# A scatter that adds: expert rows summed in a table in DRAM that starts from the normed rows

### Which function is being tuned?

```python
def decoder_layer(x, ...):
    mix, st = token_mixer(x, ...)
    x = layer_norm(ALPHA * x + mix, ln1_g, ln1_b)
    x = layer_norm(ALPHA * x + hier_moe(x, *moe_params), ln2_g, ln2_b)
    return x, st

def hier_moe(x, router_g, router_g_b, router_e, router_e_b, w_gate, w_up, w_down):
    ...
    top_w, top_i = lax.top_k(jax.nn.softmax(el_sel, axis=-1), TOP_K)      # TOP_K = 2
    top_w = top_w / jnp.sum(top_w, axis=-1, keepdims=True) * g_w
    expert_id = g_idx[..., None] * EXPERTS_PER_GROUP + top_i
    comb = jnp.sum(jax.nn.one_hot(expert_id, N_EXPERTS, dtype=jnp.float32) * top_w[..., None], axis=-2)
    h = jax.nn.silu(jnp.einsum('btd,edf->btef', x, w_gate)) * jnp.einsum('btd,edf->btef', x, w_up)
    h = h * comb.astype(x.dtype)[..., None]
    return jnp.einsum('btef,efd->btd', h, w_down)
```

### Which lines change?

`y_rows` becomes a table of one row per token and 128 spare rows. Behind the first norm SyncE's queue stores the normed rows to it. The scatter adds its rows to the table in the transfer (`compute_op=ALU.add`); a place without a row now has an index of its own among the spare rows, so that all 128 rows of every tile are sent. As two scatters may add to the same row, each waits until the one before has landed. The weights of the pairs are divided by ALPHA, and the second norm's epsilon by its square, so that the sum of the table normed is the same as before. One row per token is read back, and the two passes of VectorE that summed are gone.

```diff
@@ -184,9 +186,9 @@
                                            (k.more_e[:], [[-P, NE]], (NE - 1) * P, 0), (k.wrow[:], [[0, 1]], 0, 1),
                                            (k.iota_p[:], [[1, P]], 0, 0), (k.iota_t[:], [[1, TILES]], 0, 0),
                                            (k.meta[:, :, :, 0], [[0, 2], [P, 5]], -LOST, 1),
-                                           (k.meta[:, :, :, 1], [[N, 2], [P, 5]], -LOST, 1)):
+                                           (k.spare[:], [[0, 1]], N, 1)):
                 pool.iota(t, pattern, base=base, channel_multiplier=step, allow_small_or_imprecise_dtypes=True).then_inc(k.s_set, 1)
-            pool.wait_ge(k.s_set, 22)
+            pool.wait_ge(k.s_set, 23)
 
         @block.tensor
         def _(pe):
@@ -1234,10 +1236,10 @@
     v.scalar_tensor_tensor(k.rn[0:r, i, 1:2], k.mv[0:r, i, 0:1], -1.0, k.rn[0:r, i, 0:1], ALU.mult, ALU.mult).then_inc(s.rs, 1)
 
 
-def norm_root(act, nc, k, s, i, r):
+def norm_root(act, nc, k, s, i, r, eps=0):
 
     act.wait_ge(s.mv, i + 1)
-    nc.scalar.activation(k.rn[0:r, i, 0:1], k.mv[0:r, i, 1:2], ACT.Sqrt, bias=k.eps[0:r, 0:1]).then_inc(s.sd, 1)
+    nc.scalar.activation(k.rn[0:r, i, 0:1], k.mv[0:r, i, 1:2], ACT.Sqrt, bias=k.eps[0:r, eps:eps + 1]).then_inc(s.sd, 1)
 
 
 def norm_apply(act, nc, k, s, i, r):
@@ -1283,7 +1285,9 @@
             sp.wait_ge(k.m_wo, 5)
             gate_up(1)
             gate_up(2)
-            sp.wait_ge(n1.x, 5)
+            for i, (c, r) in enumerate(TOKENS):
+                sp.wait_ge(n1.x, i + 1)
+                sp.dma_start(k.y_rows[c:c + r], k.x1[0:r, i, :]).then_inc(k.m_set, 16)
             for n, name in enumerate(("ln2_g", "ln2_b")):
                 sp.dma_start(k.lnp[:, n, :], d[name][one].broadcast_to([P, D])).then_inc(k.m_ln2, 16)
             for e in range(3, U):
@@ -1294,8 +1298,7 @@
             sp.wait_ge(k.y_out[0], 16 * (M // 2))
             sp.wait_ge(k.y_out[1], 16 * (M // 2))
             for i, (c, r) in enumerate(TOKENS):
-                for n in range(2):
-                    sp.dma_start(k.pairs[0:r, i, n, :], k.y_rows[n * N + c:n * N + c + r]).then_inc(k.m_rows[i], 16)
+                sp.dma_start(k.x1[0:r, i, :], k.y_rows[c:c + r]).then_inc(k.m_rows[i], 16)
             for i, (c, r) in enumerate(TOKENS):
                 sp.wait_ge(n2.x, i + 1)
                 sp.dma_start(k.x_rows[c:c + r], k.x1[0:r, i, :]).then_inc(n2.st, 16)
@@ -1314,7 +1317,10 @@
 
             def scatter(t):
                 at = bass.IndirectOffsetOnAxis(ap=k.ids[:, t, 1:2], axis=0)
-                pool.indirect_dma_start(k.y_rows, at, k.out[:, t % 2, :], None, bounds_check=2 * N - 1, oob_is_err=False).then_inc(k.y_out[t % 2], 16)
+                if t >= 1:
+                    pool.wait_ge(k.y_out[(t - 1) % 2], 16 * ((t - 1) // 2 + 1))
+                pool.indirect_dma_start(k.y_rows, at, k.out[:, t % 2, :], None, bounds_check=N + P - 1, oob_is_err=True,
+                                        compute_op=ALU.add).then_inc(k.y_out[t % 2], 16)
 
             def chosen_weights(t):
                 gu, dn = weights(t)
@@ -1323,7 +1329,8 @@
                     pool.indirect_dma_start(dst, None, table, at).then_inc(k.o_in[t % 3][w], 16)
 
             pool.wait_ge(n1.st, 16 * 5)
-            pool.wait_ge(k.m_ids, 1)
+            pool.wait_ge(k.m_set, 16 * 5)
+            pool.wait_ge(k.m_ids, 2)
             gather(0)
             gather(1)
             pool.wait_ge(k.m_wid, 1)
@@ -1532,7 +1539,7 @@
                 t.then_inc(n2.c, 1)
 
             for i in range(5):
-                norm_root(act, nc, k, n2, i, TOKENS[i][1])
+                norm_root(act, nc, k, n2, i, TOKENS[i][1], 2)
                 if i >= 1:
                     norm_apply(act, nc, k, n2, i - 1, TOKENS[i - 1][1])
                 if i >= 2:
@@ -1613,11 +1620,11 @@
             step(v.tensor_reduce(k.gw[:], k.ge[:], AX.X, ALU.add))
             step(v.reciprocal(k.gw[:], k.gw[:]))
             dve.wait_ge(k.m_ra, 2)
-            step(v.tensor_scalar(b1, k.e2[:], 1.0, None, ALU.add))
+            step(v.tensor_scalar(b1, k.e2[:], 1.0, ALPHA, ALU.add, ALU.mult))
             step(v.reciprocal(b1, b1))
             step(v.tensor_tensor(b1, b1, k.gw[:], ALU.mult))
             step(v.tensor_tensor(b2, b1, k.e2[:], ALU.mult))
-            ch.step(v.tensor_copy(k.meta[:, :, :, 2], k.b12[:]))
+            ch.step(v.tensor_copy(k.meta[:, :, :, 1], k.b12[:]))
 
             dve.wait_ge(k.m_pos, 1)
             pos = ps[:, 7, 0:5 * NE].rearrange("p (i e) -> p i e", e=NE)
@@ -1651,9 +1658,10 @@
             step(v.tensor_tensor(k.cmp[:], k.iota_u[:, :, None].broadcast_to([P, MORE, NE]), a[:, None, 8:8 + NE].broadcast_to([P, MORE, NE]), ALU.is_ge))
             step(v.tensor_reduce(k.which[:], k.cmp[:], AX.X, ALU.add))
             dve.wait_ge(k.m_back, 1)
-            back = ps[:, 6, 128:128 + 3 * M].rearrange("p (c t) -> p c t", c=3)
-            v.tensor_scalar(k.ids.rearrange("p t c -> p c t"), back[:, 0:2, :], float(LOST), None, ALU.add).then_inc(k.m_ids, 1)
-            step(v.tensor_copy(k.wt[:], back[:, 2, :]))
+            back = ps[:, 6, 128:128 + 2 * M].rearrange("p (c t) -> p c t", c=2)
+            v.tensor_scalar(k.ids[:, :, 0], back[:, 0, :], float(LOST), None, ALU.add).then_inc(k.m_ids, 1)
+            v.tensor_scalar(k.ids[:, :, 1], back[:, 0, :], float(LOST), k.spare[:, 0:1], ALU.add, ALU.min).then_inc(k.m_ids, 1)
+            step(v.tensor_copy(k.wt[:], back[:, 1, :]))
             step(v.tensor_scalar(k.which[:], k.which[:], float(NE - 1), float(P), ALU.min, ALU.mult))
             v.tensor_scalar(k.wids[:], k.which[:], k.wrow[:, 0:1], None, ALU.add).then_inc(k.m_wid, 1)
 
@@ -1686,10 +1694,7 @@
             keep_out(M - 1)
 
             for i, (c, r) in enumerate(TOKENS):
-                dve.wait_ge(k.m_rows[i], 32)
-                x = k.x1[0:r, i, :]
-                step(v.scalar_tensor_tensor(x, x, ALPHA, k.pairs[0:r, i, 0, :], ALU.mult, ALU.add))
-                step(v.tensor_tensor(x, x, k.pairs[0:r, i, 1, :], ALU.add))
+                dve.wait_ge(k.m_rows[i], 16)
                 norm_stats(dve, v, k, ch, n2, i, r)
                 if i >= 1:
                     norm_shift(dve, v, k, ch, n2, i - 1, TOKENS[i - 1][1])
@@ -1883,11 +1887,11 @@
         k.iota_p, k.iota_t, k.bits = sb("iota_p", [P, P]), sb("iota_t", [P, TILES]), sb("bits", [P, 2], I32)
         k.sloti, k.tile_i = sb("sloti", [P, 2, 5], I32), sb("tile_i", [P, 2, 5], I32)
         k.wids, k.ids = sb("wids", [P, MORE], I32), sb("ids", [P, TILES, 2], I32)
-        k.meta = sb("meta", [P, 2, 5, 3])
+        k.meta, k.spare = sb("meta", [P, 2, 5, 2]), sb("spare", [P, 1])
 
         k.x_rows = nc.dram_tensor("x_rows", [N, D], F32, kind="Internal").ap()
         k.x1_rows = nc.dram_tensor("x1_rows", [N, D], F32, kind="Internal").ap()
-        k.y_rows = nc.dram_tensor("y_rows", [2 * N, D], F32, kind="Internal").ap()
+        k.y_rows = nc.dram_tensor("y_rows", [N + P, D], F32, kind="Internal").ap()
         k.gate_table = d["exp_w_gate"].rearrange("l e (p k) n -> (l e p) (k n)", k=KD)
         k.up_table = d["exp_w_up"].rearrange("l e (p k) n -> (l e p) (k n)", k=KD)
         k.down_table = d["exp_w_down"].rearrange("l e (p j) n -> (l e p) (j n)", j=2)
```

More of the change, by code:

```diff
@@ L159, in _ @@
                               k.d["x_sample"][4 * h:4 * h + 4].rearrange("b t d -> (b t) d")).then_inc(k.s_rows, 16)
-            act.wait_ge(k.s_set, 9)
+            act.wait_ge(k.s_set, 10)
             act.dma_start(k.rotrep[NOPE:HEADK, :], k.d["c_rotrep"]).then_inc(k.s_const, 16)
@@ L174, in _ @@
             pool.wait_ge(k.s_set, 8)
+            pool.memset(k.eps[:, 2:3], LN_EPS / ALPHA ** 2).then_inc(k.s_set, 1)
+            pool.wait_ge(k.s_set, 9)
             pool.memset(k.rotrep[:], 0.0).then_inc(k.s_set, 1)
             for n, t in enumerate((k.wuqn, k.wuqr)):
-                pool.wait_ge(k.s_set, 9 + n)
+                pool.wait_ge(k.s_set, 10 + n)
                 pool.memset(t[QL - P:P, 1], 0.0).then_inc(k.s_set, 1)
-            pool.wait_ge(k.s_set, 11)
+            pool.wait_ge(k.s_set, 12)
             pool.memset(k.valid[0:32, 4:5], 1.0).then_inc(k.s_set, 1)
@@ L1404, in _ @@
                 for i, (c, r) in enumerate(TOKENS):
-                    t = m.matmul(ps[:, 6, 128:128 + 3 * M], k.here[0:r, n, i, :], k.sent[0:r, n, i].rearrange("p c t -> p (c t)"),
+                    t = m.matmul(ps[:, 6, 128:128 + 2 * M], k.here[0:r, n, i, :], k.sent[0:r, n, i].rearrange("p c t -> p (c t)"),
                                  start=(n == 0 and i == 0), stop=(n == 1 and i == 4))
@@ L1643, in _ @@
             step(v.tensor_tensor(k.into[:], k.iota_t[:, None, :].broadcast_to([P, 10, TILES]), tile[:, :, None].broadcast_to([P, 10, TILES]), ALU.is_equal))
-            ch.step(v.tensor_tensor(k.sent.rearrange("p n i c t -> p (n i) c t"), k.into[:, :, None, :].broadcast_to([P, 10, 3, TILES]),
```

(9 more changed lines are left out.)

### Where does the old version spend its time?

The page is one execution under the profiler, slowest core; times in us unless marked ns, Lnnn a source line. Parts: engine busy times, 40 slices in busy tenths (PEclk is TensorE's granted clock), DMA queues, the critical chain, the costliest instruction groups (busy, mean ns, idle before and its releaser), DMA issues. The chain is left out here.

```text
span 2300.2 us, 24157 instructions
## 1 busy us (share of the span) xinstructions
PE 2010.5 (87%) x9330; PEld 1378.4 (60%) x9330; DVE 693.1 (30%) x1413; ACT 439.3 (19%) x874; POOL 359.3 (16%) x376
## 2 busy tenths in 40 slices
PE   4998898999999799999269888989999996999981
PEld 3776665888884444444158766668888644444431
DVE  1675453111113411111518644511111133111114
ACT  0124342000001111111410353410000011111113
POOL 0013061000000011133500312500000000112324
PEclk9997998999999799999579989999999996999995
DMA  8213054222224248776380221632222422788753
GB/s 242 37 48 98 1 175 133 74 69 74 74 92 167 113 182 313 307 283 221 117 172 0 84 62 47 184 101 74 74 69 87 143 97 110 268 310 303 253 190 122
DMA packets 162374, 320.28 MB, mean 139 GB/s; under 512 B 56938, under 2 KB 118984, under 8 KB 143720
## 3 DMA queue, kind: packets, MB, share of 16 engines
q1 hardware_dynamic: 100990, 199.16, 25.3%
q0 software_dynamic: 34272, 114.61, 14.5%
q10 hardware_dynamic: 26986, 4.84, 1.4%
HBM read 316.01 MB, written 40.10 MB: 155 GB/s over the span
## 5 line engine op out<-in xcount | busy, mean ns | idle before, releaser
L1165 PE MATMUL ps<-xT,space 128*128 128x272 f32 x2048 | 483.4, 395 | 11.9 <-DMA space<-in_w_in 11.9
L1165 PEld LDWEIGHTS ps<-xT,space 128*128 128x128 f32 x2048 | 391.8, 191 | 92.6 <-issue 12.0
L1432 PE MATMUL ps<-space 128*128 128x512 f32 x768 | 341.3, 598 | 0.0
L1432 PEld LDWEIGHTS ps<-space 128*128 128x128 f32 x768 | 144.2, 193 | 162.9 <-issue 162.9
L389 PE MATMUL ps<-xT,space 128*128 128x272 f32 (+1 forms) x960 | 224.9, 398 | 2.7 <-ACT space L322 2.7
L389 PEld LDWEIGHTS ps<-xT,space 128*128 128x128 f32 (+1 forms) x960 | 183.5, 192 | 43.6 <-ACT space L322 3.5
L1456 PE MATMUL ps<-space 128*128 128x512 f32 x384 | 172.8, 593 | 1.8 <-DVE space L1673 1.8
L1178 PE MATMUL ps<-space 128*128 128x272 f32 x640 | 157.1, 393 | 0.0
L1208 DVE TENSOR_TENSOR space<-space,ps 128x544 f32<-128x544 f32 x48 | 34.6, 721 | 404.4 <-PE ps L1178 404.4
L1667 DVE SCALAR_TENSOR_TENSOR space<-space,ps 128x256 f32<-128x256 f32 x48 | 31.9, 664 | 403.3 <-ACT space L1521 403.3
L1195 ACT ACTIVATE space<-ps 128x544 f32<-128x544 f32 x64 | 39.9, 624 | 586.3 <-PE ps L1165 586.3
(11 more groups left out here) (335 smaller groups left out, 2097.8 us busy)
## 6 DMA issues: line engine op xcount, KB each, us to landing
space<-in_w_in SPq DMA_DIRECT2D x44, 1024.0 KB, 5.5
space<-in_exp_w_gate SPq DMA_DIRECT2D x32, 1024.0 KB, 4.8
space<-in_exp_w_up SPq DMA_DIRECT2D x32, 1024.0 KB, 7.8
space<-in_exp_w_down SPq DMA_DIRECT2D x32, 1024.0 KB, 11.0
space<-in_w_o SPq DMA_DIRECT2D x8, 1024.0 KB, 5.9
space<-y_rows SPq DMA_DIRECT2D x16, 512.0 KB, 6.5
space<-in_p_attn SPq DMA_DIRECT2D x8, 512.0 KB, 6.4
space<-x_rows SPq DMA_DIRECT2D x8, 512.0 KB, 7.6
```

The lines of the kernel that those rows point to most:

```text
L1165: t = m.matmul(ps[:, 4 * (n % 2) + h, 0:HN], w[:, f, mi * P:(mi + 1) * P], k.xT[:, f, h, :], start=(f == 0), stop=(f == KD - 1))
L1432: i = m.matmul(ps[:, 6 + t % 2, :], k.xgT[:, t % 2, f, :], gu[:, f], start=(f == 0), stop=(f == KD - 1))
```

### What were the times without the change?

| | |
|---|---|
| time, median of 3 | 2301.09 us |
| profiled execution: time, span | 2302.01 us, 2300.2 us |
| granted TensorE clock, mean | 0.932 |
| TensorE matmul busy, whole span | 2010.5 us (87%) |
| expert loop of the first layer, 900 to 1000 us: TensorE busy, DMA share, GB/s | 97.38 us, 0.79, 303 |
| after it, 1100 to 1145 us: TensorE, VectorE, ScalarE, GpSimd busy | 8.94, 29.02, 21.63, 25.32 us |
| second norm of the first layer, a tile's mean: VectorE L1691, L1692 | 1206 ns, 2039 ns |
| second norm, a tile's mean: GpSimd L1346, L1348 | 2719 ns, 2700 ns |
| HBM read, written | 316.01 MB, 40.10 MB |

### What happened to the run time?

Change in run time: +1.7%.

With the change the kernel takes 2344.11 us (median of 9 runs, 2337.19 to 2355.32) against 2305.57 us before (median of 10): ratio 1.0171, 95% interval 1.0149 to 1.0193. It is slower by about 39 us. The profiled execution has a span of 2341.4 us, 41.2 us more than that of before, and a mean granted clock of 0.926.

What follows compares the result with a forecast made beforehand. In the loop it took TensorE as busy 97.38 of 100 us, gathers without slack and DMA engines nearly full. 2301 plus 48 us for the 32 full turns, the norm counted even, gave 2350 us, range 2285 to 2440.

Steps and rivals of the forecast that it cites:

- What a row costs: Expert loop, each scatter: all 128 rows sent and old rows fetched, 0.74 MB more, about 1.9 us of a turn.
- Where it lands: Expert loop: the next tile's gathered rows have no slack; transposes' weight load waits 18 times in one layer, 18.7 us.
- nearly full: DMA engines beside the expert loop: 311 GB/s on average, software queue 13.3% and weights' queue 67.9% of engines' time.
- 1.5 us for each of the 32 full turns, nothing for the last eight of a layer: Expert loops of both layers: 1.5 us lost per full turn, 48 us; nothing for each layer's eight end turns.
- The wait of each scatter for the one before: Expert loop: landing, 8.8 us before, comes close to the 11.9 us turn; a late scatter holds up the gather behind.
- The second norm: Behind each loop: 7 to 9 us won; against it, last scatter to first load grows from 2.2 to about 9; even.
- The other side: Whole kernel: add costs little more and is hidden, only tails count, 5 to 8 us a layer; about 2288 us; faster 0.23.

### Why the forecast of a slower kernel was right, and what in it was not

The change made the kernel slower, 2344.11 against 2305.57 us (ratio 1.0171). The main cause is that adding, and the rows of empty places, cost the DMA engines time just ahead of the gather that TensorE waits for. With plain writes and the empty places skipped, and all else of the change kept, the kernel took 2280.24 us; adding alone brought it to 2310.88, the empty places alone to 2305.27, both to 2344.11. The two costs, 31 and 25 us, and what they do together make up 64 us; the rest of the change is a gain of 24 us.

The profiled executions say where the times went, both layers together. A loop is taken from the start of the first gate and up group to the last copy out of PSUM, the gap from there to the first work on the rows that are read back:

| scatters | loops, us | TensorE idle ahead of the transposes, whole launch, us | gaps, us | all the rest, us |
|---|---|---|---|---|
| before the change | 580.6 | 32.2 | 17.3 | 1702.3 |
| plain, empty places skipped | 582.4 | 33.9 | 15.1 | 1684.1 |
| plain, all rows | 598.1 | 49.3 | 17.6 | 1682.6 |
| adding, empty places skipped | 614.0 | 52.9 | 16.5 | 1681.8 |
| adding, all rows (the change) | 629.6 | 67.3 | 27.8 | 1684.0 |

In the loops the two costs simply add up: 32 us for the add and 16 us for the empty places, whichever comes first. Most of it is TensorE waiting for the gathered rows. In the gaps they don't: only the scatters that add all 128 rows cost there, 10 to 11 us. The rest, with the norm in it, is 18 to 21 us shorter in all four.

**What a row costs (the forecast: 0.74 MB more a scatter, some 1.9 us of a turn).** The mechanism held, and in size it was close. The software queue's share of the 16 engines' time, multiplied by the span, was 333 us with plain writes and skipped places (14.6% of 2281.6), 358 us with adding (15.5% of 2312.3), 386 us with all rows plain (16.8% of 2298.3) and 454 us with both (19.4% of 2341.4). All rows are 6144 in a launch, those that hold something 2176. So a written row of 4 KB costs (386 - 333) / 3968 = 13 ns of all 16 engines, and adding costs 11 to 12 ns more, (358 - 333) / 2176 and (454 - 386) / 6144: an added row is 1.8 to 1.9 times a written one. The change costs 121 us over 48 turns, 2.5 us a turn, about a third more than the forecast's 1.9. The Trainium skill says in "DMA: Bandwidth & Descriptors", section "SDMA does more than copy", that the engines have units for such sums inline with the data. No run here shows the units; the runs show that the sum has its price in the engines' time.

**Where it lands (the forecast: the gather has no slack).** Right. A gather goes out behind the scatter and behind 3 MB of weights on the other queue. It landed 9.6 us after its issue before, 10.3 us with adding scatters and skipped places. Before, TensorE waited for it 32.2 us over the launch, after 67.3. With the gather issued ahead of the scatter, and all rows still added, the full turns took 11.4 us and TensorE never stood in 145 us, at a DMA share of 0.98. So in the full turns the loss isn't a lack of DMA time in total, but the order in one burst. The forecast called the engines nearly full; at 0.80 before the change they had room.

**1.5 us for each of the 32 full turns, nothing for the last eight of a layer (the forecast's term, 48 us).** The sum came out, its parts did not. The loops lost 49 us, 28 of them in the full turns of the two layers (17 and 11) and 21 in the last eights (14 and 7), which the forecast left out. From its fourth turn on a full turn grew by 1.3 us in the first layer (11.99 to 13.3) and by 0.9 in the second (12.04 to 12.9), and a last one by 1.5 us (11.9 to 13.4) and by 0.9 (12.7 to 13.6). Their tiles are nearly empty, so before they scattered next to nothing, and now 128 rows each; with the empty places skipped they took 12.2 and 13.2 us. The full turns are the reverse: skipping won at most 0.2 us there, dropping the add 0.9 in the first layer.

**The wait of each scatter for the one before (the forecast let it hold up the gather).** Wrong. With a place for every row and no wait the kernel took 2348.17 us, and the full turns of the first layer 13.3 us, as with it. A scatter lands after 11.1 us, and the next is due 13.3 us after it. The landing of the one before did end the wait ahead of 10 of the 48 scatters, but what that cost shows only behind the loops, where without it the gap to the norm was 2.2 us shorter.

**What the forecast didn't have: the clock.** Behind a stall of 2.28 us ahead of the transposes the granted clock was 0.57 for 4 us, mostly the 1.2 GHz level, and the next 16 multiplications took 8.73 us and not 7.03. In five of twelve full turns of the first layer they took 7.9 to 8.7 us, each behind a stall of 2.05 to 2.43 us. These five alone hold 7 of the 16 us by which the twelve turns grew. Over the launch it is 11.3 us in the gate and up group (352.6 against 341.3) and 2.7 in the transposes, over a quarter of the 49 us. It comes with the add: the group took 352.6 us also with the empty places skipped, and 341.2 to 341.4 with plain writes. The forecast reached nearly the same sum with waiting alone, which is luck.

**The second norm (the forecast: even, 7 to 9 us won and as much given back).** The gain was under-sized. Behind the first layer's loop, 9.9 us were won in the norm (40.1 to 30.2 us): GpSimd's passes are 2.35 us each now, where they were 2.7 in the mean, and start 6.6 us after the first work on the rows, before 11.6. 5.2 us were given back: the last scatter went out 3.4 us after the last copy's end, where it had been 0.8, and took 6.0 us to the first load instead of 2.2; the forecast had about 9. Net 4.7 us, and 4.5 in the second layer. So the forecast's 2350 us was near by errors that cancelled: 20 us too much for the full turns, 21 left out in the last ones, and about 9 of gain at the ends of the layers counted as none, against a time before the change that was 4 us higher in ten runs (2305.57) than in the three it started from (2301.09).

**The other side (2288 us, if the add costs little and is hidden).** Neither part of its condition held: the add cost 31 us without the empty places, and it wasn't hidden. With the add and the empty rows out, the kernel was at 2280 us. That is 8 us under this sum, as the ends of the layers then won 10 to 12 us a layer and not 5 to 8.

Not settled: the empty places cost 33 us together with the add and 25 without it. The 8 us between them are hardly clear of noise, as each of the four times is known to 4 or 5 us; the traces put them in the gaps behind the loops, where all 128 rows added cost 11 us and all 128 rows written 2.5. Why full tiles lose so little by their own empty places wasn't run. Each split of the time is from one execution of a kernel, and in the runs with plain writes the second layer's rows are others. Nor was the gather moved ahead in the kernel from before the change, which could have gained too.

### What carries over to other kernels?

A scatter that sums in the transfer saves a read and two passes, but price it as nearly two plain rows, and count the rows that it now has to send and a skipping scatter did not. Ask which transfer stands behind it in the same burst and who waits for that one: here the queue's order decided, and a gather moved ahead of the scatter gave the full turns 11.4 us with all the added traffic. Moving it also holds the scatter's buffer longer: where the weights came through the same queue, the turns took 14.4 to 14.6 us, with 13.4 to 13.6 before the move. A stall can cost TensorE twice, once in waiting and once in the clock behind it; here stalls of about 2 us did so in some turns and not in others.

### What did the hardware show that was not expected?

- An adding indirect scatter of 128 rows of 4 KB took GpSimd 1.59 us to issue, a plain one 1.01 to 1.03, whether the empty places were skipped or not.
- The old rows that an add fetches are in no byte count: 311.55 MB read from HBM with adding and with plain writes alike. Only the queue's time differs, 19.4% against 16.8%.
- A gather issued 0.43 us later behind its scatter landed no later: 9.3 us to landing in place of 9.7. That it waits for the burst ahead of it is the likely reason, not a shown one.
- The length of a stall alone did not say whether the clock fell. A stall of 2.28 us was followed by a granted clock of 0.57 for 4 us. In the first layer of the changed kernel, behind its third turn, stalls of 2.05, 2.10, 2.11, 2.28, 2.43 and 3.00 us were each followed by a slow group of 7.9 to 9.1 us, and stalls of 2.17, 2.27 and 2.46 us by one of 7.03; in the second layer one of 1.85 us was followed by 8.11.
